# Hybrid encoder block on 8 cores: background projections as single matmuls, gates copied out of PSUM, two banks of attention sums

## What was changed

The background projections are cut into parts (one matmul of 512 columns, or two of 256), and the plan places each part by its own cost among the groups, where halves or whole projections stood before. Gates (`ga`, `gf`) are copied by VectorE out of PSUM into one of two SBUF buffers (`gc`); ScalarE's tanh (`tg`) and VectorE's product (`eg`) read that copy, as later items of the plan. The sums get a second bank, used by alternate pairs of heads, so the background has two banks instead of three. The norm work of queries (`qq`), the bn_stats of tiles (`sa`, `st`) and the rotations (`kn`, `qn`) get other places in the plan, `out` waits for both its inputs at its start, and the gates of the first chunk move into the first stage.

```diff
--- before
+++ after
...
-BG = list(range(ACC + 1, 8))
+BG = list(range(ACC + 2, 8))
...
-COST = {"tr": 450, "kv": 870, "u": 865, "y1": 216, "kt": 110, "q": 865, "qt": 220, "ga": 865, "gf": 870,
-        "fx": 432, "fo": 436, "yt": 220, "out": 865}
+
+PARTS = {"tr": 2, "kv": 4, "u": 8, "q": 8, "ga": 8, "gf": 8, "out": 8}
+COST = {"tr": 225, "kv": 218, "u": 216, "y1": 216, "kt": 110, "q": 216, "qt": 220, "ga": 216, "gf": 218,
+        "fx": 432, "fo": 436, "yt": 220, "out": 216}
+
+
+def parts(*x):
+    return [x + (n,) for n in range(PARTS[x[0]])]
+
+
+def last_part(x):
+    return x[-1] == PARTS[x[0]] - 1
...
+        it += parts("u", T)[:4]
...
     add(True, ("yl", C))
     add(prev, ("yt", B))
-    add(True, ("gf", C, 0, 0), ("gf", C, 0, 1))
+    add(True, *parts("gf", C, 0))
     add(prev, ("yt", B + 1))
-    add(True, ("gf", C, 1, 0), ("gf", C, 1, 1))
+    add(True, ("tg", "gf", C, 0), *parts("gf", C, 1))
     add(nxt, ("hl", C + 1))
-    add(True, ("fx", C, 0))
-    add(prev, ("out", B, 0, 0), ("out", B, 0, 1))
-    add(True, ("fx", C, 1))
-    add(prev, ("out", B, 1, 0), ("out", B, 1, 1))
+    add(True, ("fx", C, 0), ("eg", "gf", C, 0), ("tg", "gf", C, 1))
+    add(prev, *parts("out", B, 0))
+    add(True, ("fx", C, 1), ("eg", "gf", C, 1))
+    add(nxt, *parts("q", N))
+    add(prev, *parts("out", B, 1))
+    add(nxt, ("qq", N))
     add(True, ("fo", C, 0))
     add(prev, ("os", B))
-    add(nxt, ("q", N, 0), ("q", N, 1))
+    add(nxt, *parts("q", N + 1))
     add(True, ("fx", C, 2))
-    add(prev, ("of", B), ("out", B + 1, 0, 0), ("out", B + 1, 0, 1))
     add(nxt, ("qn", N))
+    add(prev, *parts("out", B + 1, 0), ("of", B))
+    add(nxt, ("qq", N + 1))
     add(True, ("fx", C, 3))
-    add(prev, ("out", B + 1, 1, 0), ("out", B + 1, 1, 1))
+    add(nxt, *parts("ga", N))
+    add(prev, *parts("out", B + 1, 1))
+    add(nxt, ("tg", "ga", N), ("qn", N + 1))
     add(True, ("fo", C, 1))
     add(prev, ("os", B + 1))
-    add(nxt, ("q", N + 1, 0), ("q", N + 1, 1), ("ga", N, 0), ("ga", N, 1), ("qt", N))
+    add(nxt, ("qt", N), *parts("ga", N + 1), ("eg", "ga", N), ("tg", "ga", N + 1))
     add(prev, ("of", B + 1))
-    add(nxt, ("qn", N + 1), ("ga", N + 1, 0), ("ga", N + 1, 1), ("qt", N + 1))
+    add(nxt, ("qt", N + 1), ("eg", "ga", N + 1))
...
-            second = x[0] in ("u", "q", "ga", "gf", "out") and x[-1] == 1
-            out.append((out[-1][0] if second else c / tot, x))
+            out.append((out[-1][0] if within else c / tot, x))
+            if x[0] in PARTS:
+                within = not last_part(x)
...
-            plan += [("q", 0, 0), ("q", 0, 1)]
+            plan += parts("q", 0)
         if T == 27:
-            plan += [("q", 1, 0), ("q", 1, 1), ("qn", 0)]
+            plan += [("qq", 0)] + parts("q", 1)
         if T == 28:
-            plan += [("qn", 1)]
+            plan += [("qn", 0), ("qq", 1)]
+        if T == 28:
+            plan += parts("ga", 0) + [("tg", "ga", 0)]
+        if T == 29:
+            plan += [("qn", 1), ("eg", "ga", 0)] + parts("ga", 1) + [("tg", "ga", 1)]
         if T == 30:
+            plan += [("eg", "ga", 1)]
+        if T == 31:
             plan += [("qt", 0), ("qt", 1)]
...
-        return "gs", GATE[use] + 1
+        return "gc", GATE[use] + 1
...
-    th = get((512,), F32)
+    gb = [get((512,), F32) for _ in range(2)]
+    th = [get((512,), F32) for _ in range(2)]
...
-    def acc(t, ab):
-        return bank(ACC)[:, (t * 2 + ab) * 65:(t * 2 + ab + 1) * 65]
+    def acc(H, t, ab):
+        return bank(ACC + H % 2)[:, (t * 2 + ab) * 65:(t * 2 + ab + 1) * 65]
...
-        def free(use):
-            b = BEFORE[use]
+        def free(key):
+            b = BEFORE[key]
             if b is not None:
                 e.wait_ge(S[freed(b)[0]], freed(b)[1])
-            return bank(BANK[use])
+            return bank(BANK[key])
+
+        def use(x):
+
+            return free(x[:-1]) if x[-1] == 0 else bank(BANK[x[:-1]])
...
+                    if H >= 2:
+                        e.wait_ge(S["y"], H - 1)
...
             elif k == "u":
-                T, part = x[1:]
-                ps = free(x[:2]) if part == 0 else bank(BANK[x[:2]])
-                for kc in range(4 * part, 4 * part + 4):
-                    ins = e.matmul(ps, hT[T % 3][:, kc, :], wu[:, kc, :], start=(kc == 0), stop=(kc == 7))
-                if part == 1:
+                T, kc = x[1:]
+                ins = e.matmul(use(x), hT[T % 3][:, kc, :], wu[:, kc, :], start=(kc == 0), stop=(kc == 7))
+                if last_part(x):
                     ins.then_inc(S["um"], 1)
             elif k == "y1":
                 T = x[1]
@@ -612,15 +637,13 @@
...
-            elif k == "ga" and x[2] == 1:
-                A = x[1]
-                n = GATE[x[:2]]
-                e.wait_ge(S["gam"], A + 1)
-                if n >= 1:
-                    e.wait_ge(S["gs"], n)
-                e.activation(th, bank(BANK[x[:2]]), AF.Tanh, scale=0.5).then_inc(S["th"], 1)
-            elif k == "gf" and x[3] == 1:
-                C, f = x[1:3]
-                n = GATE[x[:3]]
-                e.wait_ge(S["gfm"], 2 * C + f + 1)
-                if n >= 1:
-                    e.wait_ge(S["gs"], n)
-                e.activation(th, bank(BANK[x[:3]]), AF.Tanh, scale=0.5).then_inc(S["th"], 1)
+            elif k == "tg":
+                n = GATE[x[1:]]
+                e.wait_ge(S["gc"], n + 1)
+                if n >= 2:
+                    e.wait_ge(S["gs"], n - 1)
+                e.activation(th[n % 2], gb[n % 2], AF.Tanh, scale=0.5).then_inc(S["th"], 1)
...
+            elif k in ("ga", "gf") and last_part(x):
+                n = GATE[x[:-1]]
+                if k == "ga":
+                    e.wait_ge(S["gam"], x[1] + 1)
+                else:
+                    e.wait_ge(S["gfm"], 2 * x[1] + x[2] + 1)
+                if n >= 2:
+                    e.wait_ge(S["gs"], n - 1)
+                e.tensor_copy(gb[n % 2], bank(BANK[x[:-1]])).then_inc(S["gc"], 1)
+            elif k == "eg":
+                n = GATE[x[1:]]
+                e.wait_ge(S["th"], n + 1)
+                if x[1] == "ga":
+                    C, t = x[2] // 2, x[2] % 2
+                    dst = sga[C % 2][:, t, :]
+                    if C >= 2 and t == 0:
+                        e.wait_ge(S["y"], 4 * (C - 1))
+                else:
+                    C, f = x[2:]
+                    dst = sgf[:, 2 * f:2 * f + 2, :].rearrange("p a b -> p (a b)")
+                    if C:
+                        e.wait_ge(S["fo"], 2 * (2 * (C - 1) + f) + 2)
+                e.scalar_tensor_tensor(dst, th[n % 2], 1.0, gb[n % 2], ALU.add, ALU.mult).then_inc(S["gs"], 1)
...
```

More of the change, by code:

```diff
@@ L121 @@
 UNIT_NO = {u: n for n, u in enumerate(UNITS)}
-COST = {"tr": 450, "kv": 870, "u": 865, "y1": 216, "kt": 110, "q": 865, "qt": 220, "ga": 865, "gf": 870,
-        "fx": 432, "fo": 436, "yt": 220, "out": 865}
+PARTS = {"tr": 2, "kv": 4, "u": 8, "q": 8, "ga": 8, "gf": 8, "out": 8}
[5 more added lines that the diff above has]
+    return x[-1] == PARTS[x[0]] - 1
 def pass1(lo, hi):
-    first = [("st", lo), ("st", lo + 1), ("h", lo), ("st", lo + 2), ("h", lo + 1), ("tr", lo)]
+    first = [("sa", lo), ("st", lo), ("sa", lo + 1), ("st", lo + 1), ("h", lo), ("sa", lo + 2), ("st", lo + 2), ("h", lo + 1)] + parts("tr", lo)
     its = []
     for T in range(lo, hi):
+        K = T // 2
         it = []
         if T % 2 == 0:
-            it.append(("rk", T // 2))
+            it.append(("rk", K))
+        if T + 1 < hi:
+            it += parts("tr", T + 1)
+        if T % 2 == 0 and T > lo:
+            it.append(("kn", K - 1))
+        it += parts("kv", T)
+        if T + 3 < hi:
+            it.append(("sa", T + 3))
+        it += parts("u", T)[:4]
         if T + 3 < hi:
             it.append(("st", T + 3))
+        it += parts("u", T)[4:]
         if T + 2 < hi:
             it.append(("h", T + 2))
[L139 to L142, removed]
         if T % 2 and T - lo >= 3:
@@ L170, in add @@
             out.extend(es)
-    add(C == 0, ("wc", 16), ("wc", 17), ("wc", 18), ("wc", 19), ("ga", 0, 0), ("ga", 0, 1), ("ga", 1, 0), ("ga", 1, 1))
+    if C == 0:
+        out += [("wc", 16), ("wc", 17), ("wc", 18), ("wc", 19)]
     add(nxt, ("rq", N), ("rq", N + 1))
@@ L201, in window @@
             late.append(x)
-            if i > 12 and k < 28 and x[0] not in ("u", "q", "ga", "gf", "out"):
+            if i > 24 and k < 28 and (x[0] not in PARTS or last_part(x)):
                 late.append(("wc", k))
@@ L211, in tail @@
     B = 2 * C
-    return [("yt", B), ("yt", B + 1), ("out", B, 0, 0), ("out", B, 0, 1), ("out", B, 1, 0), ("out", B, 1, 1), ("os", B),
-            ("out", B + 1, 0, 0), ("out", B + 1, 0, 1), ("of", B), ("out", B + 1, 1, 0), ("out", B + 1, 1, 1), ("os", B + 1), ("of", B + 1)]
+    return ([("yt", B), ("yt", B + 1)] + parts("out", B, 0) + parts("out", B, 1) + [("os", B)]
```

(120 more changed lines are left out.)

43 lines of the change are left out of this document (9 added, 34 removed).

## What the kernel has to compute

```python
h = _rmsnorm(x, ln_w)
q, k, v, g_a, u_f, g_f = split(h @ w_in)        # 512, 128, 128, 512, 512, 512 columns
q = rope(_rmsnorm(q)); k = rope(_rmsnorm(k))     # 8 query heads, 2 key/value heads of 64
y_attn = softmax(q k^T / 8) v * silu(g_a)        # bidirectional
y_four = (real(fft2(u_f)) @ w_f + b_f) * silu(g_f)
y = x + concat(y_attn, y_four) @ w_out
return _rmsnorm(y, final_norm)                   # for the prompt (8, 4096, 1024) and the sample (2, 8192, 1024)
```

## The kernel as it stood

| what | value |
|---|---|
| median of 3 | 3066.97 us (3065.35 to 3067.54) |
| the profiled execution: time / span of the slowest core | 3067.18 us / 3065.6 us |
| PE, ACT, DVE, POOL busy | 2480.3, 2138.9, 1165.4, 641.4 us |
| exponentials (L707) | 2048 of 1023 ns, 2008.9 us busy |
| chain that ended last, by engine | PE 57%, ACT 15%, DVE 11%, issue 10%, POOL 4% |

### Profiler output for the unedited kernel

One profiled execution on the slowest core, in us unless ns is written; L12 is line 12 of the kernel. 1 busy time (PEld: TensorE's weight loads), 2 busy tenths in 40 slices (PEclk: granted clock), 3 DMA queues, 4 the chain that ended last, 5 costly groups with the idle time before them and its releaser, 6 DMA issues.

```text
span 3065.6 us, 74856 instructions; the slowest of 8 cores (3052.2 to 3065.6 us)
## 1 busy us (share of the span) xinstructions
PE 2480.3 (81%) x26064; PEld 1486.7 (48%) x26064; DVE 1165.4 (38%) x2872; ACT 2138.9 (70%) x2337; POOL 641.4 (21%) x1067
## 2 busy tenths in 40 slices
PE   4867877787887788788878887878888888888887
PEld 3434444444454455445444554545454554545454
DVE  3555445544554464455445532212121212121202
ACT  3546655566566566666666666889888888888886
POOL 4642122222321222222222221101010101010100
PEclk8989999999999999999999999999999999999999
DMA  6843222111211111111211110000000000010100
GB/s 206 262 140 96 64 63 70 52 53 52 66 52 46 59 60 60 53 52 53 66 53 52 53 52 31 16 30 15 30 15 30 22 23 33 13 37 9 36 2 29
DMA packets 83348, 168.91 MB, mean 55 GB/s; under 512 B 17584, under 2 KB 37808, under 8 KB 82992
## 3 DMA queue, kind: packets, MB, share of 16 engines
q1 hardware_dynamic: 82992, 164.12, 16.8%
HBM read 120.05 MB, written 44.04 MB: 54 GB/s over the span
## 4 chain that ended last, share of the span: by engine, by line
PE 57%; ACT 15%; DVE 11%; issue 10%; POOL 4%; DMA 1%; DVEq 1%; ACTq 0%; SPq 0%; POOLq 0%
PE psum L538 24%; ACT arena L707 15%; PE psum L558 12%; PE psum L690 5%; PE psum L596 4%; PE psum L649 3%; PE psum L622 2%; DVE arena L776 2%; PE psum L638 2%; PE psum L590 1%; PE psum L659 1%; DVE arena L812 1%; DVE arena L813 1%; DVE arena L831 1%; DVE arena L882 1%
## 5 line engine op out<-in xcount | busy, mean ns | idle before, releaser
L707 ACT ACTIVATE arena<-psum 128x1024 bf16<-128x1024 f32 x2048 | 2008.9, 1023 | 560.9 <-PE psum L558 362.8
L538 PE MATMUL psum<-arena 128*128 128x512 bf16 x4096 | 1258.3, 389 | 301.3 <-ACT arena L707 273.8
L558 PEld LDWEIGHTS psum<-arena 128*128 128x128 bf16 x16384 | 801.8, 99 | 658.3 <-issue 222.1
L558 PE MATMUL psum<-arena 128*128 128x65 bf16 x16384 | 870.3, 196 | 122.3 <-DVE arena L776 121.6
L538 PEld LDWEIGHTS psum<-arena 128*128 128x128 bf16 x4096 | 317.0, 99 | 539.5 <-issue 414.2
L979 POOL TENSOR_TENSOR arena<-arena 128x256 f32<-128x256 f32 (+1 forms) x96 | 61.5, 640 | 861.9 <-DVE arena L892 487.1
L690 PE MATMUL psum<-arena 128*128 128x512 bf16 x768 | 202.5, 389 | 9.2 <-DVE arena L831 8.8
L1045 POOL TENSOR_SCALAR arena<-arena 128x1 f32<-128x1 f32 x48 | 9.2, 191 | 916.8 <-DVE arena L960 916.8
L596 PE MATMUL psum<-arena 128*128 128x512 bf16 x768 | 198.7, 389 | 1.0 <-DVE arena L831 1.0
L948 DVE TENSOR_TENSOR arena<-psum,arena 128x512 f32<-128x512 f32 x96 | 66.3, 690 | 310.6 <-PE psum L690 310.6
L917 DVE SCALAR_TENSOR_TENSOR arena<-arena,psum 128x512 bf16<-128x512 f32 x48 | 33.0, 688 | 234.6 <-ACT arena L750 234.6
(11 more groups left out here) (87 smaller groups left out, 2244.6 us busy)
## 6 DMA issues: line engine op xcount, KB each, us to landing
arena<-xs SPq DMA_DIRECT2D x80, 512.0 KB, 3.5
arena<-xp SPq DMA_DIRECT2D x64, 512.0 KB, 4.3
yp<-arena SPq DMA_DIRECT2D x32, 512.0 KB, 2.7
hts<-arena SPq DMA_DIRECT2D x48, 256.0 KB, 4.5
arena<-hts SPq DMA_DIRECT2D x24, 512.0 KB, 3.5
arena<-w_in SPq DMA_DIRECT2D x32, 256.0 KB, 4.6
yo<-arena SPq DMA_DIRECT2D x16, 512.0 KB, 2.7
arena<-mt SPq DMA_DIRECT2D x24, 256.0 KB, 3.3
```

The lines of the kernel that those rows point to most:

```text
L538: ins = e.matmul(bank(S_BASE[i % 2] + n), kT[jb][:, kt * 128:(kt + 1) * 128], qT[C % 2][:, hp, :], start=True, stop=True)
L558: ins = e.matmul(acc(t, ab), pT[i % 3][:, o:o + 128], vx[jb][:, kt, ab, :], start=(kt == 0 and t == 0 and ab == 0), stop=(kt == nkt(C) - 1 ...
L707: e.activation(pT[i % 3][:, 0:512 * len(g)], bank(S_BASE[i % 2], len(g)), AF.Exp, scale=0.125).then_inc(S["ex"], 1)
```

## On the chip

New time over old: 0.8917, so faster.

The changed kernel takes 2733.5 us (median of its runs) against 3066.2, a ratio of 0.8917, 95% interval 0.8899 to 0.8934: 333 us less, inside the predicted range.

A forecast was written before the change was run, and what follows sets the result against it. TensorE was taken to bound the prompt chunks and ScalarE the sample chunks, so their idle time there counts. 3067 - 150 (prompt) - 120 (sample) + 5 (first stage) gives about 2800 us, range 2690 to 2945.

The forecast's parts named there:

- 150 forecast: Prompt chunks: 254 us of TensorE waits over 2.63 stretches, about 100 us taken back by bank waits, 150 us counted as gain.
- 120 forecast: Sample chunks: ScalarE's waits of 125.5 us in 1000 make 150 over about 1200 us, of which 120 us count.
- 5 more forecast: First stage: it gains gate work, which adds about 5 us.
- the feared outcome: Prompt chunks: 38 background uses per chunk each wait 0.69 us more, 420 us against 270 saved; about 3210 us; slower 0.08.
- three waits of TensorE in the prompt chunks: Prompt stretch of 600 us: three waits make 96.7 of TensorE's 113.6 us idle, and the change aims at each.
- parts for scores behind an exponential: Prompt stretch: TensorE's scores wait 46.9 of 600 us for an exponential; evenly placed parts were to cure it.
- values behind the division: Prompt stretch: values wait 27.7 of 600 us for the division emptying the single sums bank; a second bank removes it.
- the transposes of queries: Prompt stretch: query transposes wait 22.1 of 600 us behind the rotation; the rotation was to stand further ahead.
- parts placed evenly keep TensorE from running ahead and falling behind: Prompt stretch: even placement was to steady TensorE, aimed at the 46.9 us of scores waiting behind an exponential.
- New waits on two background banks: Prompt chunks: with two background banks more reuses wait for VectorE, taking back about 100 us of the 254.

## Afterwards

### Why the total was right and the causes were not

- The forecast was 2800 us, 267 less; measured were 2733.5, 333 less. By stage: prompt chunks 150 forecast, 191 measured; sample chunks 120 forecast, 145 measured; first stage 5 more forecast, 4 measured. Which engine bounds where (TensorE in the prompt chunks, ScalarE in the sample chunks), and that its idle time there is what can be won, held. That the 150 of the prompt chunks came out near 191 is luck in part: the part of the change that it named first, even parts, cost time there, and gains that the sum did not have made up for it. (The sum also took the prompt chunks for 1580 us, where they are 1678, and 3067 + 420 - 270, for the feared outcome, is 3217, put down there as about 3210.)

- The main cause of the gain is when VectorE, GpSimd and ScalarE come to the work that TensorE, or ScalarE's next exponential, waits behind. Shown in two parts. The order of the plan: with the new order alone, everything else as before, the kernel took 2926.1 us, 140 less, all in the prompt chunks (1526 instead of 1678 us). And tanh as a later item on a copied gate: with the gates read from PSUM at once the changed kernel took 2869.2 us, 136 more; with the copy kept but tanh taken at once, 3025.0 us, 292 more, ScalarE waiting 308 us for copies. So the copy pays only with the later tanh; the later tanh without the copy was not tried.

- What the order does was seen by putting parts of it back. Before, VectorE did the statistics and norm of later token tiles ahead of copying a tile's transposes out of PSUM; a copy started 3.3 us behind its transposes, and the bank stayed taken. With that alone put back into the changed kernel it took 2813.2 us, 80 more; with the rotation of keys put back too 2860.1, 127 more, and TensorE waited some 100 us for that copy. In the kernel before, late work of VectorE showed above all under another name: values waited 97.7 us for the division, in which VectorE was at query items for 24 us and at items of token tiles for 20, and the new order alone cut it to 38.8; and transposes of queries waited 44.9 us for GpSimd, which it cut to 0.3. The Trainium skill, in "Trainium Architecture — The Big Picture", section "Inside one NeuronCore", says that each engine has its own instruction stream and that engines meet only at semaphores; the trace agrees: with the transposes done, VectorE still ran 2.5 us of statistics and norm that stood ahead of the copy in its own stream.

- The prediction named three waits of TensorE in the prompt chunks and a cure for each: evenly placed parts for scores behind an exponential, the second bank for values behind the division, an earlier rotation for the transposes of queries. The step that failed is the first, that parts placed evenly keep TensorE from running ahead and falling behind. With the halves put back the changed kernel took 2730.0 us, no different, and TensorE waited 22 us behind exponentials in the prompt chunks, with even parts 33; with the even parts but the gates read from PSUM at once it was 106, with the copy kept but tanh at once 157, and in the kernel before 130. What removed that wait is the copied gate with the later tanh, which the prediction counted in the prompt chunks as a cost only: 90 of its 136 us lie there. Even parts cost 74 us in the prompt chunks (1412.5 with halves against 1486.6). TensorE waits 129 us for VectorE there with even parts and 83 with halves, and 37 against 22 us for ScalarE, so 61 of the 74 us are waits; why even parts make more of them was not tried. In the sample chunks the cure was right: even parts take 63 us off there (1082.6 to 1019.5), and ScalarE's waits go from 125.5 to 15.5 us in 1000 with all parts of the change together.

- The cure for the transposes, the rotation further ahead of them, held: that wait went from 44.9 us in the prompt chunks to 4.4 after.

- The second bank of sums did remove its wait, but the prediction took the whole wait for time. With one bank of sums and three for the background the changed kernel took 2778.1 us, 45 more. In the prompt chunks values then waited 64.6 us for the division, but the other waits for VectorE were 65 us instead of 129, so that TensorE's waits for the three engines were 184 us in all against 177: the second bank of sums and the third background bank are worth nearly the same there. Of the 45 us, 17 lie in the prompt chunks and 25 in the sample chunks.

- New waits on two background banks were put at 100 us. By the run just told they are about 63 us (129 against 65). TensorE's waits for VectorE in the prompt chunks are 129 us after, as before (130), though the division's 97.7 us are gone from them; but some of those 129 are not for a bank: transposes wait 23 us for the norm of their tile. The feared outcome, 420 us of new waits, did not come.

- What the prediction left out is the clock. The granted clock over the prompt chunks rose from 0.94 to 0.98 after (0.98 with the new order alone, 0.95 with the tiles' old order). In the trace's clock records the lower of the two levels, 1.2 GHz instead of 2.4, was granted for 186 of 1678 us before and for 63 of 1487 after, and TensorE was busy in 160 and 54 us of that. Work at half speed loses half of its time, so I estimate 80 us lost before and 27 after, worked out from these figures. The busy time agrees: TensorE's in the prompt chunks fell from 1364 us to 1307 (core 1, whose records are complete) for the same matmuls, 57 of the 191 us; the rest is idle time, and the waits fell by 135 (312 to 177). With the tiles' old order put back it is 1358 us again. So late work cost time in two ways, but no run set the clock apart from the waits.

- Open: the parts do not add up. Undone one at a time they cost 127 (tiles' order), 136 (gates), 45 (sums) and -4 us (even parts), 304 of 333; the places of the query, gate and output items were not undone by themselves.

### What to carry to other kernels

In a kernel whose engines walk one common list, look for the operation that sets a buffer or a bank free and ask what its engine does ahead of it: a new order, which puts work that nobody waits for yet behind such operations, took 140 us of 3066 off this kernel with no other change. Here an operation that waits for another engine did better later in its own engine's queue (2733.5 against 3025.0 us), and a copy that sets a bank free paid only together with that. Even placement gained 63 us where ScalarE bounds and cost 74 where TensorE does, so try it stage by stage.

### What the runs showed of the hardware that was not expected

An idle time of TensorE of about 2 us can cost more than itself: behind one of 2.16 us, four matmuls of 512 columns took 1.90 us, where they take 1.02 at the higher level. Not every one does: in the prompt chunks before there are 118 idle times of over 1.5 us, and 42 records of the lower level. The Trainium skill, in "TensorE: Matmul & The Clock Gate", section "HAM oscillation — how this bites in real kernels", describes the like for a kernel that waits longer, for transfers, between bursts of matmuls: the slow start is paid anew each time. The trace agrees as far as it goes: the two kernels with the most waits in the prompt chunks (312 us before, 292 with the copy kept and tanh at once) have the lowest granted clocks there, 0.94 and 0.93, and the one with the fewest (115 us, halves put back) the highest, 0.99.
